# Dilated attention on sorted queries and keys, HGRN2 scores with row halves in turn, routing tile by tile: a change to a hybrid decoder layer on one Trainium2 core

## The chip, the cores and the metric

The kernel runs on one core of a Trainium2 chip. The core has five engines that run their own instruction streams: TensorE (PE in the profile, its weight loads PEld), VectorE (DVE), ScalarE (ACT), GpSimd (POOL) and SyncE (SP), which issues most of the transfers. They meet by semaphores only. The metric is the device time of one execution, in microseconds, lower is better.

## What is computed

One layer of a decoder trunk on 512 tokens of width 1024, all in f32. The first half is a token mixer: one wide input projection feeds four branches (a Mamba-2 scan, dilated attention, differential attention, an HGRN2 recurrence), whose outputs are merged with sigmoid gates. The second half routes each token to two of 64 experts. The parts that the change touches:

```python
DIL_PAIRS = ((128, 1), (512, 4), (2048, 16))      # (window, dilation) of head groups 0, 1, 2
# dilated attention of a group: queries and keys are taken with a stride of dil
def to_sub(t):
    return t.reshape(b, sub_len, dil, DIL_HPG, dh).transpose(0, 2, 1, 3, 4).reshape(b * dil, sub_len, DIL_HPG, dh)
...
sc = jnp.einsum("nbqhd,nbkhd->nbhqk", qb, kb).astype(jnp.float32) * (dh ** -0.5)

# HGRN2, inside a chunk
attn = jnp.einsum("bhik,bhjk,bhijk->bhij", qi, ki, decay)
o_intra = jnp.einsum("bhij,bhjv->bhiv", attn, vi)

# routing: best group, then the top two experts of it
_, idx = lax.top_k(jnp.where(in_group, sel, MASK_VALUE), TOP_K)
wts = jnp.take_along_axis(scores, idx, axis=-1)
wts = wts / jnp.sum(wts, axis=-1, keepdims=True)
```

## The kernel before

The program is written by hand, one stream per engine, and the order of each stream is the order of its code. `T` is 512 tokens in `NT` = 4 tiles of 128. TensorE works through the projection (`project`, output tiles of 8 products of 128x512), and between the small products of the branches it is given output tiles or merge tiles (`emit`, `FILL`) to fill its time. ScalarE copies each output out of the two banks `proj_ps` (`drain`), VectorE multiplies and adds the merge tiles (`add_in`).

**HGRN2 (L840 to L853).** The scores inside a chunk are built on eight levels, each a set of 32 products with 64 rows of contraction: for each of 4 token tiles `i` and both row halves `s` of the array, 4 products `n` go to a bank of their own (`bank[q % 6]`). VectorE picks each bank by a mask (`pick`, L1513, semaphore `hg_pick`), and then scales the operands of the next level (L1531, L1532, `hg_scaled`), for which TensorE waits. From level 1 on a merge tile (L721, L726) stands ahead of each level on TensorE.

**Dilated attention (L883 to L921).** For each group `g` TensorE projects queries, keys and values (12 output tiles), waits for ScalarE's copies of all of them (`proj_out`), and issues the scores: four blocks of four 128x128 products in groups 1 and 2, four of four and four of three in group 0. `tokens_of` (L83) gives the operands: 128 tokens next to each other in group 0, every fourth token in groups 1 and 2. VectorE masks a block and takes its maximum (L1568, L1570, `dl_masked`), ScalarE takes the exponentials (L1222). ScalarE copies the queries of the next group over those of this one once the scores of this one are done (`dl_score`). The values are read much later, by L919.

**Routing (L975 to L1001, L1620 to L1725).** After the output projection VectorE normalizes tile after tile (`norm_tile`), TensorE transposes it (L948), VectorE and ScalarE copy it out (`h2T_out`), TensorE multiplies it by the router (L956, `routed`), and ScalarE takes the sigmoid of all four tiles at once (`scored`). VectorE finds the best group and the two experts (`best8`, `top8`, one-hot tiles `hot`), and releases `hot_ready`. TensorE counts rows per expert and ranks them (L981 to L986, `ranked`), VectorE rounds the counts up to blocks, TensorE and VectorE find the end of each expert's blocks (`ends_done`, `ended_ready`) and from them the expert of each block (`blk_exp`, L1708). `n_pairs` and `blk_exp` both raise `plan_ready`; SP waits for 2 and then issues the weights of the first two pairs of blocks (L496, L501). The rank of each row goes on into a list of rows (`list_terms`, `list_ready`), by which GpSimd gathers the tokens (L590). The expert loop then runs over 23 pairs of blocks; SP loads weights two pairs ahead, and waits for the products of an older pair (`gu_done`, `down_done`) before it reuses their place.

## Time and profile before

| | us |
|---|---|
| median of three runs | 1671.86 |
| the three runs | 1678.08, 1671.86, 1670.19 |
| the profiled execution | 1676.51 |
| its span in the trace | 1674.8 |
| TensorE busy | 1464.6 (87%) |
| VectorE busy | 425.6 (25%) |
| ScalarE busy | 321.2 (19%) |
| bytes moved | 260.20 MB |

A record of the trace is one instruction on its engine. A product in f32 is two records on TensorE, each with its weight load. The time of a matmul record is longer than the distance to the next one, since matmuls are pipelined; so distances between starts tell the pace. Idle time stands in brackets, with what released the engine.

### The profile page before, as it was taken

What the parts mean: (1) busy time and instruction counts of PE and PEld (TensorE: products, weight loads), DVE (VectorE), ACT (ScalarE), POOL (GpSimd) and SP (SyncE); (2) the same over time, 40 slices, a digit from 0 to 9 for tenths busy, and PEclk for the clock granted to TensorE, in tenths of its full rate; (3) what the DMA queues carried; (4) which work ended last, traced back from release to release, by engine and by line L of the source; (5) the groups of instructions that cost most, each with busy time, mean ns of one, the idle gap of its engine ahead of it and who ended that gap; (6) DMA issues with size and microseconds to landing.
All of it is one profiled execution on the core that took longest, in us unless ns stands there. A gap on an engine that the chain in (4) does not pass through costs nothing.

```text
span 1674.8 us, 14458 instructions
## 1 busy us (share of the span) xinstructions
PE 1464.6 (87%) x5365; PEld 735.2 (44%) x5365; DVE 425.6 (25%) x847; ACT 321.2 (19%) x620; POOL 79.8 (5%) x146
## 2 busy tenths in 40 slices
PE   5999998887899999999999999999956778787872
PEld 2454544433445555545474655545433232232320
DVE  2003335333355664202010033111350101101014
ACT  3013122222263322103011031001111010101011
POOL 2000000000000000000000010000002111111110
PEclk9989999989899999999999999999967999999996
DMA  9013222112312112112121122223009999999974
GB/s 353 26 62 140 101 101 101 50 51 101 123 41 76 39 39 88 51 61 90 51 101 50 47 69 76 88 76 107 26 26 407 424 425 425 424 422 398 404 323 157
DMA packets 91571, 260.20 MB, mean 155 GB/s; under 512 B 10128, under 2 KB 35968, under 8 KB 73856
## 3 DMA queue, kind: packets, MB, share of 16 engines
q1 hardware_dynamic: 83152, 248.82, 38.3%
q0 software_dynamic: 7456, 8.51, 1.5%
q10 hardware_dynamic: 912, 2.16, 0.3%
q8 instruction: 36, 0.59, 0.1%
q14 instruction: 15, 0.12, 0.0%
HBM read 260.98 MB, written 16.30 MB: 166 GB/s over the span
## 4 chain that ended last, share of the span: by engine, by line
PE 73%; DMA 18%; DVE 4%; ACT 2%; issue 1%; SPq 1%; ACTq 0%; DVEq 0%; POOL 0%; POOLq 0%
PE proj_ps L704 19%; DMA w_ring<-in_w_expert_up 15%; PE proj_ps L721 13%; PE proj_ps L701 12%; PE proj_ps L726 7%; PE bank L1022 6%; PE bank L972 3%; PE bank L851 2%; DMA w_ring<-in_w_in 1%; PE bank L897 1%; PE proj_ps L630 1%; PE bank L799 1%; PE bank L818 1%; SPq L496 1%; PE bank L919 1%
## 5 line engine op out<-in xcount | busy, mean ns | idle before, releaser
L704 PE MATMUL proj_ps<-hT,w_ring 128*128 128x512 f32 x736 | 328.2, 606 | 2.5 <-DMA w_ring<-in_w_in 2.5
L721 PE MATMUL proj_ps<-hT,w_ring 128*128 128x512 f32 x512 | 227.9, 598 | 0.9 <-DVE branchT L1601 0.9
L704 PEld LDWEIGHTS proj_ps<-hT,w_ring 128*128 128x128 f32 x736 | 142.2, 195 | 181.2 <-issue 177.6
L701 PE MATMUL proj_ps<-w_ring,hT 128*128 128x512 f32 x448 | 199.6, 605 | 5.9 <-DMA w_ring<-in_w_in 3.6
L721 PEld LDWEIGHTS proj_ps<-hT,w_ring 128*128 128x128 f32 x512 | 96.8, 192 | 117.1 <-issue 114.9
L701 PEld LDWEIGHTS proj_ps<-w_ring,hT 128*128 128x128 f32 x448 | 101.3, 228 | 101.8 <-issue 79.5
L1022 PE MATMUL bank<-w_ring,arena 128*64 128x512 f32 x384 | 93.2, 642 | 25.1 <-DMA w_ring<-in_w_expert_up 23.9
L726 PE MATMUL proj_ps<-branchT,w_ring 128*128 128x512 f32 x256 | 115.1, 592 | 0.0
L1094 ACT ACTIVATE arena<-proj_ps 128x512 f32<-128x512 f32 x70 | 41.5, 593 | 360.6 <-PE proj_ps L704 227.7
L1022 PE MATMUL bank<-hT,arena 128*64 128x512 f32 x176 | 84.5, 636 | 21.2 <-DMA branchT<-in_w_expert_up 21.2
L1022 PE MATMUL bank<-branchT,arena 128*64 128x512 f32 x176 | 84.5, 637 | 0.0
L726 PEld LDWEIGHTS proj_ps<-branchT,w_ring 128*128 128x128 f32 x256 | 48.6, 190 | 61.2 <-issue 61.2
L1022 PEld LDWEIGHTS bank<-w_ring,arena 128*64 128x64 f32 x384 | 29.3, 147 | 88.6 <-issue 86.6
L1729 DVE TENSOR_TENSOR arena<-arena,bank 128x256 f32<-128x256 f32 x23 | 9.7, 421 | 229.4 <-ACT arena L1278 229.4
L1278 ACT ACTIVATE arena<-bank 128x256 f32<-128x256 f32 x23 | 8.8, 383 | 307.7 <-PE bank L1022 307.7
L1090 ACT ACTIVATE arena<-proj_ps 128x512 f32<-128x512 f32 x32 | 19.1, 597 | 234.0 <-PE proj_ps L721 234.0
L1469 DVE TENSOR_TENSOR arena<-arena,proj_ps 128x512 f32<-128x512 f32 x32 | 22.0, 687 | 151.6 <-PE proj_ps L726 151.3
L1735 DVE TENSOR_TENSOR arena<-bank,arena 128x512 f32<-128x512 f32 x46 | 31.8, 691 | 110.9 <-PE bank L1037 110.9
L1022 PEld LDWEIGHTS bank<-hT,arena 128*64 128x64 f32 x176 | 24.8, 146 | 78.6 <-issue 75.4
L1037 PE MATMUL bank<-arena 128*64 128x512 f32 x192 | 43.8, 598 | 15.1 <-ACT arena L1281 14.0
L972 PE MATMUL bank<-w_ring,arena 128*128 128x512 f32 x128 | 55.4, 592 | 0.0
L1037 PE MATMUL bank<-branchT,arena 128*64 128x512 f32 x176 | 40.2, 598 | 13.8 <-ACT arena L1281 11.5
(380 smaller groups left out, 1348.0 us busy)
## 6 DMA issues: line engine op xcount, KB each, us to landing
w_ring<-in_w_in SPq DMA_DIRECT2D x18, 2048.0 KB, 7.4
w_ring<-in_w_expert_gate SPq DMA_DIRECT2D x24, 1024.0 KB, 12.3
w_ring<-in_w_expert_up SPq DMA_DIRECT2D x24, 1024.0 KB, 16.5
arena<-in_w_expert_down SPq DMA_DIRECT2D x24, 1024.0 KB, 18.4
branchT<-in_w_expert_down SPq DMA_DIRECT2D x22, 1024.0 KB, 21.7
w_ring<-in_w_ada SPq DMA_DIRECT2D x10, 2048.0 KB, 8.8
w_ring<-in_w_in SPq DMA_DIRECT2D x16, 1024.0 KB, 4.9
hT<-in_w_expert_gate SPq DMA_DIRECT2D x11, 1024.0 KB, 11.6
```

The lines of the kernel that those rows point to most:

```text
L701: mm = pe.matmul(ps[:], tokens_of(hT[:, k, :], TOKEN_MAJOR[name], m), w[:, k, :], start=(k == 0), stop=(k == KD - 1))
L704: mm = pe.matmul(ps[:], w[:, k, P * m:P * m + P], hT[:, k, :], start=(k == 0), stop=(k == KD - 1))
L721: mm = pe.matmul(proj_ps[0][:], g_slot[slot][:, k, c0:c0 + P], hT[:, k, :], start=(k == 0), stop=(k == KD - 1))
L726: mm = pe.matmul(proj_ps[1][:], m_slot[slot][:, k, c0:c0 + P], branchT[:, b * KB + k, :], start=(k == 0), stop=(k == KB - 1))
L851: mm = pe.matmul(bank[q % 6][:, P * n:P * n + P], keys[64 * s:64 * s + 64, n, P * i:P * i + P], queries[64 * s:64 * s + 64, n, P * i:P * i ...
L972: mm = pe.matmul(bank[4 + o % 2][:], merged[:, k, P * i:P * i + P], w_slot[n % 2][:, k, :], start=(k == 0), stop=(k == KD - 1))
L1022: mm = pe.matmul(GU_BANK[s % 2][BLK * a:BLK * a + BLK, :], xgT[s % 2][:, k, BLK * a:BLK * a + BLK], w_wide[2 * (s % 2) + a][:, :, k, :], s ...
L1037: mm = pe.matmul(bank[4 + half][BLK * a:BLK * a + BLK, :], hidT[:, j, BLK * a:BLK * a + BLK], w_down[2 * (s % 2) + a][:, j, 512 * half:512 ...
L1090: act.activation(gate_sb[:, m % 2, :], proj_ps[0][:], ACT.Sigmoid).then_inc(gate_out, 1)
L1094: act.activation(dst, proj_ps[o % 2][:, 0:dst.shape[-1]], ACT.Copy).then_inc(proj_out, 1)
L1469: d(dve.tensor_tensor(gate_sb[:, t % 2, :], gate_sb[:, t % 2, :], proj_ps[1][:], ALU.mult), merge_mul)
L1735: dve.tensor_tensor(yb[s][:, c], bank[4 + half][:], bc_gate2[:, c], ALU.mult).then_inc(y_ready, 1)
```

## The change

Five edits. (1) ScalarE copies queries and keys of groups 1 and 2 out of PSUM with a stride of four tokens and writes them sorted by the token's residue; the scores then read 128 neighbours. (2) The scores of a group wait for the copies of its keys, not for those of its values. (3) In HGRN2 the two row halves alternate product by product; both banks of a pair are waited for together. (4) Sigmoid and choice of experts run for tiles 0 to 2 first and for tile 3 after. (5) The counts come first on TensorE, with a semaphore of their own (`counted`), the expert list comes ahead of the rank arithmetic on VectorE, and the weights of the two experts (`pair_s`) are computed after the row list.

```diff
+        RESIDUES = ("q_b1", "k_b1", "q_b2", "k_b2")
...
                 for i in range(NT):
-                    for s in range(2):
-                        q = 8 * lv + 2 * i + s
-                        if q >= 6:
-                            pe.wait_ge(hg_pick, q - 5)
-                        for n in range(NT):
-                            mm = pe.matmul(bank[q % 6][:, P * n:P * n + P], keys[64 * s:64 * s + 64, n, P * i:P * i + P],
+                    q = 8 * lv + 2 * i
+                    if q >= 6:
+                        pe.wait_ge(hg_pick, q - 4)
+                    for n in range(NT):
+                        for s in range(2):
+                            mm = pe.matmul(bank[(q + s) % 6][:, P * n:P * n + P], keys[64 * s:64 * s + 64, n, P * i:P * i + P],
                                            queries[64 * s:64 * s + 64, n, P * i:P * i + P], start=True, stop=True)
-                        mm.then_inc(hg_score, 1)
+                            if n == NT - 1:
+                                mm.then_inc(hg_score, 1)
...
-                pe.wait_ge(proj_out, out_ready(f"v_b{g}"))
+                pe.wait_ge(proj_out, out_ready(f"k_b{g}"))
...
-                        mm = pe.matmul(bank[n % 4][:, P * c_:P * c_ + P], tokens_of(dl_q[:, j, :], g, a),
-                                       tokens_of(dl_k[:, j, :], g, a - 1 if prev else a), start=True, stop=True)
+                        key = a - 1 if prev else a
+                        mm = pe.matmul(bank[n % 4][:, P * c_:P * c_ + P], dl_q[:, j, P * a:P * a + P],
+                                       dl_k[:, j, P * key:P * key + P], start=True, stop=True)
...
+                        if name in RESIDUES:
+                            src, dst = src.rearrange("p (i r) -> p r i", r=4), dst.rearrange("p (r i) -> p r i", r=4)
+                        act.activation(dst, src, ACT.Copy).then_inc(proj_out, 1)
...
             sum_squares(3)
+            score(slice(0, NT - 1))
             h2T_out(3)
-            act.wait_ge(routed, NT)
-            act.activation(scores, bank[2][:, 0:NT * N_EXP].rearrange("p (i e) -> p i e", i=NT), ACT.Sigmoid).then_inc(scored, 1)
+            score(slice(NT - 1, NT))
...
+            early, late = slice(0, NT - 1), slice(NT - 1, NT)
+            group_scores(early)
             h2T_out(3)
...
+            choose(early)
+            group_scores(late)
+            choose(late)
             d(dve.memset(endc[:], 0.0))
...
-            dve.wait_ge(ranked, 1)
+            dve.wait_ge(counted, 1)
```

`group_scores` and `choose` hold the instructions of before, for the tiles that they are given:

```python
def group_scores(tiles):
    dve.wait_ge(scored, 1 if tiles.start == 0 else 2)
    n, own = tiles.stop - tiles.start, range(tiles.start, tiles.stop)
    d(dve.tensor_tensor(sel[:, tiles, :], scores[:, tiles, :], over(bc[:, B_RB:B_RB + N_EXP], n), ALU.add))
    for i in own:
        for g in range(GROUPS):
            (d if (i, g) == (own[-1], GROUPS - 1) else d.free)(dve.max(best8[:, GROUPS * i + g, :], sel[:, i, 8 * g:8 * g + 8]))
```

TensorE in the second HGRN2 level, from its first product, before; the bank's number tells the half (even banks take row half 0, odd ones half 1), and a row stands for as many products as it ends with:

```order
L851 MATMUL bank2<-arena 128x128 [waits hg_pick,hg_scaled]
L851 MATMUL bank2<-arena 128x128 x3
L851 MATMUL bank3<-arena 128x128 [waits hg_pick]
L851 MATMUL bank3<-arena 128x128 x3
L851 MATMUL bank4<-arena 128x128 [waits hg_pick]
```

The same place now:

```order
L852 MATMUL bank2<-arena 128x128 [waits hg_pick,hg_scaled]
L852 MATMUL bank3<-arena 128x128
L852 MATMUL bank2<-arena 128x128
L852 MATMUL bank3<-arena 128x128
L852 MATMUL bank2<-arena 128x128
L852 MATMUL bank3<-arena 128x128
L852 MATMUL bank2<-arena 128x128
L852 MATMUL bank3<-arena 128x128
L852 MATMUL bank4<-arena 128x128 [waits hg_pick]
```

The four products of a bank no longer stand together; those of its partner stand between them, and every second bank has lost its own wait.

TensorE from `hot_ready` to the row list, before; `ones` sums over the partitions, `upper_strict` makes the ranks, `nbc` are the blocks per expert:

```order
L981 MATMUL bank<-arena,upper_strict 128x256 [waits hot_ready]
L983 MATMUL bank<-arena,ones 128x192
L985 MATMUL bank<-arena,ones 128x64
L986 MATMUL bank<-ones,arena 64x1
L988 MATMUL bank<-nbc,upper 64x1 [waits nbc_ready]
L990 MATMUL bank<-arena,ones 1x80 [waits ended_ready]
L995 MATMUL bank<-arena 128x88 [waits list_terms]
```

Now:

```order
L984 MATMUL bank<-ones,arena 64x1 [waits hot_ready]
L985 MATMUL bank<-arena,ones 128x64
L986 MATMUL bank<-arena,upper_strict 128x256
L988 MATMUL bank<-arena,ones 128x192
L991 MATMUL bank<-nbc,upper 64x1 [waits nbc_ready]
L993 MATMUL bank<-arena,ones 1x80 [waits ended_ready]
L998 MATMUL bank<-arena 128x88 [waits list_terms]
```

The two counts stand ahead of the two rank products, which now lie between the counts and the block ends.

VectorE from the end of the last one-hot sums to the expert of each block, before (the row with `x80` that reads a bank is `blk_exp`):

```order
L1692 SCALAR_TENSOR_TENSOR arena<-ones,arena 128x64 [waits dve_order]
L1693 TENSOR_SCALAR n_pairs_f<-arena 1x1 [waits dve_order]
L1694 TENSOR_SCALAR n_pairs<-n_pairs_f 1x1 [waits dve_order]
L1697 COPY endc<-bank 64x1 [waits ends_done,plan_ready]
L1698 TENSOR_SCALAR arena<-iota_blk,endc 64x80 [waits dve_order]
L1700 TENSOR_TENSOR arena<-arena 128x64 [waits ended_ready]
L1701 TENSOR_SCALAR arena<-arena 128x64 [waits dve_order]
L1703 TENSOR_TENSOR arena<-bank,arena 128x256 [waits dve_order]
...
L1708 TENSOR_SCALAR arena<-bank 1x80 [waits owners_done,dve_order]
```

Now:

```order
L1712 SCALAR_TENSOR_TENSOR arena<-ones,arena 128x64 [waits dve_order]
L1715 COPY endc<-bank 64x1 [waits ends_done,dve_order]
L1716 TENSOR_SCALAR arena<-iota_blk,endc 64x80 [waits dve_order]
L1717 TENSOR_SCALAR n_pairs_f<-arena 1x1 [waits ended_ready]
L1718 TENSOR_SCALAR n_pairs<-n_pairs_f 1x1 [waits dve_order]
L1720 TENSOR_SCALAR arena<-bank 1x80 [waits owners_done,plan_ready]
L1722 TENSOR_TENSOR arena<-arena 128x64 [waits plan_ready]
L1723 TENSOR_SCALAR arena<-arena 128x64 [waits dve_order]
L1726 TENSOR_TENSOR arena<-bank,arena 128x256 [waits ranked,dve_order]
```

The owners (`blk_exp`) stand right behind the list of ended blocks, and the pair count between them; the rank arithmetic, five larger instructions and two small ones, comes after.

## Rows read from the trace of the kernel before

**Rows 1.** The page, chain that ended last, share of the span by engine.

```profile
PE 73%; DMA 18%; DVE 4%; ACT 2%; issue 1%; SPq 1%; ACTq 0%; DVEq 0%; POOL 0%; POOLq 0%
```

**Rows 2.** Timeline of TensorE, HGRN2: start, duration, engine, line, tiles, count.

```profile
536.86 5.04 PE L851 MATMUL bank<-arena 64*128 64x128 f32 x64
541.82 7.13 PE L721 MATMUL proj_ps<-hT,w_ring 128*128 128x512 f32 x16
...
552.32 5.03 PE L851 MATMUL bank<-arena 64*128 64x128 f32 x64
```

**Rows 3.** Busy by window, L851 alone; records in flight in brackets.

```profile
537.25:537.26 0.01, 0.01 (x2) 0.01 (x2) 1.00 0.00 0
538.20:538.21 0.01, 0.01 (x5) 0.01 (x4) 1.00 0.29 102
```

**Rows 4.** Timeline of VectorE, levels 1 and 4 of HGRN2.

```profile
538.25 5.00 DVE L1513 COPY_PREDICATED arena<-level_mask,bank 128x512 f32<-128x512 uint32 x8
...
544.42 1.22 DVE L1532 TENSOR_TENSOR arena<-arena 128x1024 f32<-128x1024 f32 x1
...
584.90 5.00 DVE L1513 COPY_PREDICATED arena<-level_mask,bank 128x512 f32<-128x512 uint32 x8
```

**Rows 5.** Line L897 alone: duration in ns, least/median/most.

```profile
L897 PEld LDWEIGHTS bank<-arena x120: 186/330/333, 779.1 to 968.3; 128*128 128x128 f32 x120
L897 PE MATMUL bank<-arena x120: 275/415/601, 779.1 to 968.5; 128*128 128x128 f32 x120
```

**Rows 6.** Timeline of TensorE, dilated scores of groups 0 and 1.

```profile
779.07 5.06 PE L897 MATMUL bank<-arena 128*128 128x128 f32 x42 [0.69 <-ACT arena L1094]
...
870.04 7.90 PE L897 MATMUL bank<-arena 128*128 128x128 f32 x32 [0.69 <-ACT arena L1094]
```

**Rows 7.** Timeline of ScalarE, one copy out of the projection.

```profile
862.52 0.60 ACT L1094 ACTIVATE arena<-proj_ps 128x512 f32<-128x512 f32 x1 [6.27 <-PE proj_ps L701]
```

**Rows 8.** Timeline of TensorE, routing.

```profile
1233.01 3.67 PE L956 MATMUL bank<-arena,hT 128*128 128x64 f32 x16 [0.85 <-DVE hT L1629]
1246.46 1.22 PE L981 MATMUL bank<-arena,upper_strict 128*128 128x256 f32 x2 [9.79 <-DVE arena L1675]
...
1248.12 0.53 PE L985 MATMUL bank<-arena,ones 128*128 128x64 f32 x2
1248.58 0.37 PE L986 MATMUL bank<-ones,arena 128*64 128x1 f32 x2
1249.58 0.37 PE L988 MATMUL bank<-nbc,upper 64*64 64x1 f32 x2 [0.63 <-DVE nbc L1690]
1250.96 0.42 PE L990 MATMUL bank<-arena,ones 64*1 64x80 f32 x2 [1.01 <-DVE arena L1698]
```

**Rows 9.** Timeline of VectorE, routing.

```profile
1228.90 1.22 DVE L1625 TENSOR_TENSOR branchT<-branchT,arena 128x1024 f32<-128x1024 f32 x1
1232.26 0.69 DVE L1629 COPY hT<-bank 128x512 f32<-128x512 f32 x1 [2.13 <-PE bank L948]
...
1237.66 2.27 DVE L1651 MAX8 arena<-arena 128x8 f32<-128x8 f32 x32
...
1245.67 0.74 DVE L1675 TENSOR_TENSOR arena<-arena 128x64 f32<-128x64 f32 x3
...
1253.71 0.23 DVE L1708 TENSOR_SCALAR arena<-bank 1x80 uint32<-1x80 f32 x1
```

**Rows 10.** Busy by window, VectorE alone, the choice of experts.

```profile
1237.20:1246.44 9.24, 8.62 (x70) 0.50 0.00 0
```

**Rows 11.** Busy by window, expert loop: PE, PEld, DVE, ACT, POOL, clock, DMA share, GB/s.

```profile
1310.00:1640.00 330.00, 259.33 (x1176) 97.98 (x1176) 36.48 (x61) 36.65 (x84) 48.61 (x80) 0.96 0.96 397
```

**Rows 12.** Timeline of SP's queue, the first expert weights.

```profile
1256.16 0.37 SPq L496 DMA_DIRECT2D w_ring<-in_w_expert_gate  x1
```

**Rows 13.** The chain, in order of time: the first gather and pair 0's products.

```profile
1262.98 7.70 DMA arena<-h_rows,pair_tok
...
1274.03 8.66 PE bank L1022 x32
```

More of the change, by code:

```diff
@@ L980, in _ @@
             pe.wait_ge(hot_ready, 1)
+            pe.matmul(bank[5][0:N_EXP, 0:1], hot_sum[:, NT - 1, :], ones[:, 0:1], start=True, stop=True)
+            pe.matmul(bank[4][:, 0:N_EXP], ones[:], hot_sum[:, NT - 1, :], start=True, stop=True).then_inc(counted, 1)
             pe.matmul(bank[3][:, 0:NT * N_EXP], upper_strict[:], both_hot[:].rearrange("p i e -> p (i e)"), start=True, stop=False,
@@ L983, in _ @@
             pe.matmul(bank[3][:, N_EXP:NT * N_EXP], ones[:], hot_sum[:, 0:NT - 1, :].rearrange("p i e -> p (i e)"), start=False, stop=True,
[L984 to L986 removed]
+                      skip_group_check=True).then_inc(ranked, 1)
             pe.wait_ge(nbc_ready, 1)
@@ L1260, in _, with score @@
                 h2T_out(i)
+            def score(tiles):
+                act.wait_ge(routed, tiles.stop)
+                act.activation(scores[:, tiles, :], bank[2][:, N_EXP * tiles.start:N_EXP * tiles.stop].rearrange("p (i e) -> p i e", e=N_EXP),
+                               ACT.Sigmoid).then_inc(scored, 1)
             sum_squares(3)
+            score(slice(0, NT - 1))
             h2T_out(3)
-            act.wait_ge(routed, NT)
-            act.activation(scores, bank[2][:, 0:NT * N_EXP].rearrange("p (i e) -> p i e", i=NT), ACT.Sigmoid).then_inc(scored, 1)
+            score(slice(NT - 1, NT))
             act.wait_ge(plan_ready, 2)
@@ L1672, in _ @@
-            d(dve.tensor_tensor(both_hot[:], hot[0], hot[1], ALU.add))
-            d(dve.tensor_copy(hot_sum[:, 0, :], both_hot[:, 0, :]))
-            for i in range(1, NT):
-                d(dve.tensor_tensor(hot_sum[:, i, :], hot_sum[:, i - 1, :], both_hot[:, i, :], ALU.add), hot_ready if i == NT - 1 else None)
-            for s in range(2):
-                d(dve.tensor_tensor(picked[:], hot[s], scores, ALU.mult))
-                d(dve.tensor_reduce(pair_s[:, :, s], picked[:], AX_X, ALU.add))
@@ new lines, in choose @@
+            def choose(tiles):
+                n, own = tiles.stop - tiles.start, range(tiles.start, tiles.stop)
+                last_tile = lambda i: d if i == own[-1] else d.free
+                best = best8[:].rearrange("p (i g) m -> p i g m", i=NT)
+                d(dve.tensor_tensor(grp_score[:, tiles, :], best[:, tiles, :, 0], best[:, tiles, :, 1], ALU.add))
+                for i in own:
+                    last_tile(i)(dve.max(top8[:, i, :], grp_score[:, i, :]))
+                for i in own:
+                    last_tile(i)(dve.max_index(top_i[:, i, :], top8[:, i, :], grp_score[:, i, :]))
+                d(dve.tensor_copy(top_f[:, tiles, :], top_i[:, tiles, :]))
+                d(dve.tensor_tensor(grp_pen[:, tiles, :], over(iota_grp[:], n), along(top_f[:, tiles, 0], GROUPS), ALU.not_equal))
+                d(dve.tensor_scalar(grp_pen[:, tiles, :], grp_pen[:, tiles, :], NEG, None, ALU.mult))
+                groups = sel[:, tiles, :].rearrange("p i (g e) -> p (i g) e", g=GROUPS)
+                d(dve.tensor_tensor(groups, groups, along(grp_pen[:, tiles, :].rearrange("p i g -> p (i g)"), 8), ALU.add))
+                for i in own:
+                    last_tile(i)(dve.max(top8[:, i, :], sel[:, i, :]))
+                for i in own:
+                    last_tile(i)(dve.max_index(top_i[:, i, :], top8[:, i, :], sel[:, i, :]))
+                d(dve.tensor_copy(top_f[:, tiles, :], top_i[:, tiles, :]))
+                for s in range(2):
+                    (d if s else d.free)(dve.tensor_tensor(hot[s][:, tiles, :], over(iota_exp[:], n), along(top_f[:, tiles, s], N_EXP), ALU.is_equal))
+                d(dve.tensor_tensor(both_hot[:, tiles, :], hot[0][:, tiles, :], hot[1][:, tiles, :], ALU.add))
+                for i in own:
+                    if i == 0:
+                        d(dve.tensor_copy(hot_sum[:, 0, :], both_hot[:, 0, :]))
+                    else:
+                        d(dve.tensor_tensor(hot_sum[:, i, :], hot_sum[:, i - 1, :], both_hot[:, i, :], ALU.add), hot_ready if i == NT - 1 else None)
@@ L1722, in _ @@
             d(dve.tensor_scalar(row_list[:, LIST_PAIR:2 * LIST_PAIR], bank[2][:, LIST_PAIR:2 * LIST_PAIR], 2.0 * T, None, ALU.add), list_ready)
+            for s in range(2):
+                d(dve.tensor_tensor(picked[:], hot[s], scores, ALU.mult))
+                d(dve.tensor_reduce(pair_s[:, :, s], picked[:], AX_X, ALU.add))
+            d(dve.tensor_reduce(pair_z, pair_s, AX_X, ALU.add))
+            d(dve.reciprocal(pair_z, pair_z))
+            d(dve.tensor_tensor(pair_s, pair_s, along(pair_z, 2), ALU.mult))
             n_valid = dve.value_load(n_pairs[0:1, 0:1], min_val=MIN_PAIRS, max_val=N_PAIR)
```

46 lines of the change are left out of this document (9 added, 37 removed).

## The prediction

> **What bounds the kernel now.** First the chain of waits, for which engine holds the end [rows 1]: TensorE has 73% of it and DMA 18%. So I cut the span in two. Up to about 1227 us, the mixers, the merges and the output projection, TensorE runs almost without a gap, and whatever shortens its own work or its few waits there moves all that follows. From about 1256 us the expert weights stream with DMA at a share of 0.96 [rows 11]; that stretch has a fixed length and moves as a whole with its first issue. Between them lies the routing, where VectorE and short dependent steps hold the end and TensorE idles up to 9.79 us [rows 8]. The edits touch all three, so I sum three shifts: HGRN2 scores, dilated scores, routing.
>
> **HGRN2 scores: row halves in turn.** Each of the eight levels issues 32 products, 64 records (an f32 product is two), in 8 banks of 8 records. Read the level that starts at 536.86: scores, then 15.46 us after that start the next level [rows 2]. Its records start over 4.76 us (5.04 less the last record's 0.27), 74 ns each. Two samples of 10 ns [rows 3] tell why: two records in flight while one half runs alone, five when a bank of the other half is also under way. So the halves already run beside each other, but only where a bank ends and the next begins. One half alone goes at the 112 ns of the contiguous 128-column products (42 records of group 0 in 5.06 us, less 0.28 for the last one and 0.1 for the first load, over 41 steps, 0.114) [rows 6]. With halves alternating product by product both stay fed: 112/2 = 56 ns, 64 x 56 = 3.59 us, 0.1 for the first load, 3.69. I keep 56 since the second sample shows both halves moving at their own pace, weight loads included.
>
> Is VectorE in the way? The last bank pair now waits for two picks instead of one, `hg_pick` q-4. The picks begin 1.39 us after the level's scores (538.25 against 536.86) and take 0.61 each, so the second ends at 1.39 + 0.61 + 0.71 = 2.7, just before the pair is due at 0.1 + 3 x 0.9 = 2.8: levels 1 to 3 come down from 4.76 to 3.7, 1.06 each. From level 4 on the picks begin at 1.66 (584.90 against 536.86 + 3 x 15.46 = 583.24) [rows 4]: the pair starts at 3.04, with 0.1 for a load that isn't ahead, and ends at 4.04: 0.72 each. Level 0, whose picks begin late, already waits for the second pick and loses 0.1. Sum 3 x 1.06 + 4 x 0.72 - 0.1 = **5.9 us**. Cover: queued behind the scores on TensorE stands a merge tile of over 10 us, and the next level's scores wait for the scaling that ends at 545.6, 6.7 us before they start [rows 2, 4]; with levels 1.1 us shorter 5.6 us are left. Bounds: 0 (no new overlap) and 8 x 1.07 = 8.6 (no pick ever late).
>
> The 74 ns of today's level [rows 2] don't tell whether issue allows 56. The Trainium skill, "TensorE: Matmul & The Clock Gate", section "Wait — 56ns, not 53.3ns?", has the sequencer spend about 62 ns on each matmul when the hardware doesn't decode it; by that estimate the whole sum would be some 1.5 us smaller.
>
> **Dilated scores: sorted queries and keys.** One source line serves the three groups and its records fall in two kinds: weight loads of 186 ns at least and 330 in the middle, matmuls of 275 and 415 [rows 5]. Group 0 reads contiguous tokens, groups 1 and 2 every fourth. Group 1's 32 records take 7.90 us (235 each), group 0's 0.114 each [rows 6]. Group 2 repeats group 1. After the edit all are of the quick kind: 32 x (0.235 - 0.112) = 3.95, and 0.1 for the first load, 4.05 per group, **8.1 us**. Within a group there are as many banks as products of four, so nothing waits for VectorE; what was 1.9 us per bank on TensorE becomes VectorE's 1.4 and ScalarE's 1.6, which run beside the next projection.
>
> What it adds: 16 ScalarE copies read PSUM at a stride. No row shows that access, so I bound it: from the contiguous copy's 0.60 us [rows 7] up to 6.87, its pace beside the projections, since it has 6.27 us of idle before it and TensorE needs the bank only one output later. Within that the cost is zero; beyond it, sixteen times the excess. The Trainium skill, "SBUF — State Buffer", puts lines of 8 bytes in PSUM and a penalty on strided access; doubled copies would still be hidden.
>
> **Scores wait for the keys alone.** Before each group TensorE idles 0.69 us for ScalarE's copy of the last value tile [rows 6]; where nothing is waited for, records overlap by 0.07 (the modelled end of the record before against the next start). 0.76 x 3 = **2.3 us**. Behind that wait are queued only the scores; VectorE's masks and ScalarE's exponentials wait for them in idle time. The values are used only after the merges, tens of microseconds later.
>
> **Routing by tile.** Before, all four tiles are routed on VectorE between 1237.2 and 1246.4, 9.2 us [rows 9, 10], after the last projection of the router (1233.01, 3.67 us) [rows 8]. Now three tiles go first. Their group scores (24 of 32 maxima, 2.27 x 3/4 = 1.7, and one sum, about 0.35) start when the last norm ends at 1230.1 and end at 1232.2, when the copy of the last tile starts anyway (1232.26) [rows 9]: free. The sigmoid for them sits in ScalarE's idle time. Then `choose` for three tiles beside the router projection: of the 9.2 us, 2.7 are group scores; the other 6.5 shrink to 5.3 (half of them scales with tiles, half is fixed). 1232.95 + 5.3 = 1238.3, later than the last sigmoid (about 1237.1). The last tile costs 13 small steps at 0.25 or less [rows 9], 2.75, and a quarter of the per-tile instructions, 1.2: 4.0. `hot_ready` at 1242.3 instead of 1246.4: **4.1 us**. Bounds 2 and 5.
>
> **Counts first, expert list first.** From `hot_ready` to the block owners (end of L1708 at 1253.94) pass 7.5 us. TensorE now counts first: two column records (0.37) and two of 64 columns (0.46) [rows 8], ready about 1.0 after `hot_ready`, not 2.5. The ranks, 1.66 us (1246.46 to 1248.12) [rows 8], now stand ahead of the block ends on TensorE, so `ends_done` comes at about 3.0, not 3.5; this is where part of the gain is lost. VectorE no longer has `pair_s` and the pair count ahead of them and takes them at 3.1; the list of ended blocks, TensorE's 0.42 for the owners [rows 8], L1708's 0.23 [rows 9] and the hand-overs end at 4.35, with no rank work between. 7.55 - 4.35 = **3.2 us**; bounds 1.5 and 4.5. `pair_s` moves behind the row list, where VectorE waits for the first pair (from 1274.03) [rows 13], and is wanted at the very end: nothing.
>
> SP waits for `plan_ready` 2, reads registers, and issues the first weights 2.2 us after the owners [rows 12]: 1256.16 becomes 1248.8. The gather of rows gains less (4.1 + 0.7 = 4.8). Does DMA then run dry? It carries two pairs ahead, 12.6 MB, at 397 GB/s 32 us [rows 11], to about 1281 or later; the third pair is issued when pair 0's first products end, 1274.03 + 8.66 = 1282.7 [rows 13], less 4.8, 1277.9. It stays full, so the stream moves by the full 4.1 + 3.2 = **7.3 us**.
>
> **The sum.** 5.9 + 8.1 + 2.3 + 7.3 = 23.6 us. The profiled execution took 1676.51 us with a span of 1674.8: 1652.9 on its own basis. It lies 4.65 above the median of the three runs, so against the median 1671.86: **1648.3 us**.
>
> **Rivals.**
> 1. The halves gain little. Today's level may run at the limit of issue rather than of the halves. Halfway, at 65 ns, a level takes 4.2 us and the term falls to 3.6: 1650.6; at 74 ns it is 0: 1654.2. For it: overlap is shown only where a bank ends [rows 3], never for a whole level. Against: five records in flight at such a point. Chances 0.12 and 0.06.
> 2. The gather sets the start. It takes 7.70 us with the weights already streaming [rows 13] and now begins deeper in their stream. If DMA drains before pair 0 ends, the stream moves by 4.8 at most, and less where the gather slows: 1650.8 to 1655. For it: the margin is only 3 us. Chance 0.12.
> 3. Slower. Alternating halves end the overlap, and each change of half costs an empty array. Place: the 64 records of a level. Price: 64 x 0.112 = 7.2 us, plus the difference between a record and its pace, 0.27 - 0.11 = 0.16, at 31 changes, 5.0; 12.2 against 4.76, 7.4 x 8 = 59 us, 1713. It decides from the point where a level takes 7.0: with no overlap and no penalty the kernel stands at about 1673, no change. Against: five records in flight [rows 3]. Chance 0.03, and 0.02 for the point of no change.
> 4. The scores are slow for another reason than the stride, and the copies are paid for nothing: 1656.4. Group 0 on the same line speaks against it [rows 5, 6]. Chance 0.03.
>
> My forecast has 0.62.
>
> **How the numbers follow.** Terms at their bounds: halves 3 to 8, dilated scores 9.5 to 11 with the wait, routing 4 to 9. That gives 1644 to 1655; single executions of the kernel before spread over 8 us (1670.19 to 1678.08), so I put 1641 to 1658, which takes in rivals 1, 2 and 4 and leaves out 3. A measurement of this kernel tells about 0.5%, 8.4 us, from no change. Faster by more: 0.95; within: 0.02; slower: 0.03.
>
> **What would show it.** Levels of 3.7 and 4.0 us in TensorE's timeline, 14.4 to 14.8 us apart. All records of the score line at 186 and 275 ns, groups 1 and 2 at 3.8 us, no 0.69 us idle before them. ScalarE's copies of q and k longer, perhaps, with no wait on TensorE behind them. The three-tile group scores ahead of the last h2T copy, `hot_ready` about 9.3 us after the router projection of the last tile starts instead of 13.4, the owners 4.3 after it, and the first weights 2.2 after them. A gap in DMA between 25 and 35 us after the first weights, or a level as long as before, would prove me wrong.

## The result, and the profile after

| | before | changed |
|---|---|---|
| median, us | 1671.24 (4 runs, 1670.19 to 1678.08) | 1651.78 (4 runs, 1646.35 to 1655.61) |
| profiled execution | 1676.51, span 1674.8 | 1654.82, span 1653.1 |

The ratio is 0.9873, 95% interval 0.983 to 0.9915: 1.27%, or 21.2 us, faster; the two medians differ by 19.5 us. The prediction was 1648.3 with a range of 1641 to 1658, so the time lies 3.5 us above it and inside the range.

Read the changed trace by the same stages, always as the distance between two landmarks of one trace. TensorE's timeline, HGRN2, answers to [rows 2]:

```profile
538.04 3.95 PE L852 MATMUL bank<-arena 64*128 64x128 f32 x64
541.92 7.13 PE L722 MATMUL proj_ps<-hT,w_ring 128*128 128x512 f32 x16
...
552.41 3.95 PE L852 MATMUL bank<-arena 64*128 64x128 f32 x64
...
581.17 4.20 PE L852 MATMUL bank<-arena 64*128 64x128 f32 x64
```

A level takes 3.95 instead of 5.04 us, from the first start to the last 3.68; the level at 581.17 and those behind it take 4.20 (3.93, or 3.94). Levels follow each other by 14.37 instead of 15.46, from the fifth on by 14.6. From the first HGRN2 product to the last: 113.54 before, 106.98 now, **6.56 us** less.

Dilated scores, the same view, to [rows 6]:

```profile
772.69 4.95 PE L900 MATMUL bank<-arena 128*128 128x128 f32 x42
...
862.72 3.73 PE L900 MATMUL bank<-arena 128*128 128x128 f32 x32
...
948.69 3.73 PE L900 MATMUL bank<-arena 128*128 128x128 f32 x32
```

Line L900 alone, to [rows 5] (ns, least/median/most), and ScalarE's copies of group 1's first queries and keys, now at a stride of four, to [rows 7]:

```profile
L900 PEld LDWEIGHTS bank<-arena x120: 186/192/192, 772.3 to 952.0; 128*128 128x128 f32 x120
L900 PE MATMUL bank<-arena x120: 272/275/377, 772.7 to 952.1; 128*128 128x128 f32 x120
```

```profile
L1100 ACT ACTIVATE arena<-proj_ps x4: 598/598/598, 835.4 to 856.0; 128x512 f32<-128x512 f32 x4
```

Only the quick kind of record is left, the idle of 0.69 us before each group is gone, and the strided copy takes 598 ns against 597 contiguous. From the last HGRN2 score to the first product of L909 (L906 before), which stands behind the dilated scores and a few merge tiles, pass 11.13 us less.

Routing, VectorE and then TensorE, to [rows 9] and [rows 8]:

```profile
1213.65 0.36 DVE L1661 TENSOR_TENSOR arena<-arena,bc 128x192 f32<-128x192 f32 x1
1214.05 1.73 DVE L1664 MAX8 arena<-arena 128x8 f32<-128x8 f32 x24
1215.81 0.69 DVE L1641 COPY hT<-bank 128x512 f32<-128x512 f32 x1
1216.42 0.19 DVE L1671 TENSOR_TENSOR small<-arena 128x24 f32<-128x24 f32 x1
...
1221.81 0.23 DVE L1661 TENSOR_TENSOR arena<-arena,bc 128x64 f32<-128x64 f32 x1
...
1225.76 0.23 DVE L1694 TENSOR_TENSOR arena<-arena 128x64 f32<-128x64 f32 x1
...
1230.06 0.23 DVE L1720 TENSOR_SCALAR arena<-bank 1x80 uint32<-1x80 f32 x1 [0.23 <-PE bank L993]
```

```profile
1216.56 3.67 PE L959 MATMUL bank<-arena,hT 128*128 128x64 f32 x16 [0.91 <-DVE hT L1641]
1226.04 0.37 PE L984 MATMUL bank<-ones,arena 128*64 128x1 f32 x2 [5.81 <-DVE arena L1694]
1226.34 0.69 PE L985 MATMUL bank<-arena,ones 128*128 128x64 f32 x2
1226.81 1.17 PE L986 MATMUL bank<-arena,upper_strict 128*128 128x256 f32 x2
1227.77 0.85 PE L988 MATMUL bank<-arena,ones 128*128 128x192 f32 x2
1228.55 0.37 PE L991 MATMUL bank<-nbc,upper 64*64 64x1 f32 x2
1229.52 0.42 PE L993 MATMUL bank<-arena,ones 64*1 64x80 f32 x2 [0.60 <-DVE arena L1716]
```

The 24 maxima of tiles 0 to 2 end just as the last copy is due; they hold it up by 0.05 us. From the router products of tile 3 to the last one-hot sum pass 9.42 us instead of 13.40, from there to the end of the expert list 4.31. SP's queue, to [rows 12]:

```profile
1232.49 0.37 SPq L497 DMA_DIRECT2D w_ring<-in_w_expert_gate  x1
```

The first weights come 23.67 us earlier in the span than before, of which 16.51 were there at the output projection already; routing gave **7.16**. The stages that the change touches gave 6.56 + 11.13 + 7.16 = 24.85 us. The spans differ by 21.7. The rest was lost in stretches whose code is the same in both kernels, and the section on the prediction puts them in a table.

### The profile page after: what moved, and what is told of

Same layout as the page of the kernel before. It is cut to its first block, busy times and chain, and to the rows that moved or that the text cites. A ratio compares the mean times of both kernels' runs of the same rounds, so it can differ in the third digit from the quotient of the medians.

```text
span 1653.1 us, 14471 instructions
## 1 busy us (share of the span) xinstructions
PE 1449.1 (88%) x5365; PEld 718.6 (43%) x5365; DVE 427.8 (26%) x857; ACT 320.8 (19%) x621; POOL 80.1 (5%) x146
## 4 chain that ended last, share of the span: by engine, by line
PE 74%; DMA 16%; DVE 5%; ACT 2%; issue 1%; SPq 1%; ACTq 0%; DVEq 0%; POOL 0%; POOLq 0%
PE proj_ps L705 20%; DMA w_ring<-in_w_expert_up 14%; PE proj_ps L722 14%; PE proj_ps L702 12%; PE proj_ps L727 7%; PE bank L1025 6%; PE bank L975 3%; DMA w_ring<-in_w_in 1%; PE bank L852 1%; PE proj_ps L631 1%; PE bank L800 1%; PE bank L922 1%; PE bank L819 1%; SPq L497 1%; PE proj_ps L698 1%
## 5 line engine op out<-in xcount | busy, mean ns | idle before, releaser
L1025 PE MATMUL bank<-w_ring,arena 128*64 128x512 f32 x384 | 100.1, 681 | 29.1 <-DMA w_ring<-in_w_expert_up 27.8
L1025 PE MATMUL bank<-hT,arena 128*64 128x512 f32 x176 | 79.4, 605 | 13.5 <-DMA branchT<-in_w_expert_up 13.5
L1025 PE MATMUL bank<-branchT,arena 128*64 128x512 f32 x176 | 79.5, 605 | 0.0
L1040 PE MATMUL bank<-branchT,arena 128*64 128x512 f32 x176 | 40.2, 598 | 13.8 <-ACT arena L1293 11.5
```

Of the source, the lines that this page charges most:

```text
L1025: mm = pe.matmul(GU_BANK[s % 2][BLK * a:BLK * a + BLK, :], xgT[s % 2][:, k, BLK * a:BLK * a + BLK], w_wide[2 * (s % 2) + a][:, :, k, :], s ...
L1040: mm = pe.matmul(bank[4 + half][BLK * a:BLK * a + BLK, :], hidT[:, j, BLK * a:BLK * a + BLK], w_down[2 * (s % 2) + a][:, j, 512 * half:512 ...
```

## The experiments

All are variants of the changed kernel. What counts in each is the distance between two landmarks of its own trace, against the same distance in the changed kernel's. Most ran once, and a single whole time says little here: wait_values took 1654.99 us, queries_unsorted 1656.14, keys_unsorted 1657.52, tiles_together 1654.17 and ranks_first 1652.91, while the changed kernel alone spread from 1646.35 to 1655.61.

**halves_apart.** HGRN2 in the old order.

```diff
-                    q = 8 * lv + 2 * i
-                    if q >= 6:
-                        pe.wait_ge(hg_pick, q - 4)
-                    for n in range(NT):
-                        for s in range(2):
+                    for s in range(2):
+                        q = 8 * lv + 2 * i + s
+                        if q >= 6:
+                            pe.wait_ge(hg_pick, q - 5)
+                        for n in range(NT):
```

> The changed kernel with the HGRN2 products in the old order (bank by bank, one half after the other, each bank with its own wait), all else as changed. Theory: the new order alone shortened the levels; levels 1 to 3 go back from 3.68 us (first to last start) to 4.76, levels 4 to 7 from 3.93 to 4.76, the time from the first HGRN2 product to the first of dilated attention grows by 6.6 us and the whole by 6 to 7 us. Rival (the shift in HGRN2 came from somewhere else, such as the waits on the scaling): levels stay near 3.7 and 3.9, and the whole grows by less than 2 us.

TensorE's timeline, the second level:

```profile
531.19 5.04 PE L852 MATMUL bank<-arena 64*128 64x128 f32 x64
```

Levels of 5.04 us are back, and HGRN2 is 6.56 us longer, to the hundredth what the change had taken. The whole: 1654.40 us median, ratio to before 0.9888 (0.9862 to 0.9914). This median is only 2.6 above the changed kernel's, less than expected; the lowest times, 1653.04 and 1646.35, differ by 6.7. Why medians of four blur this is told below.

**banks_in_turn.** Banks alternate, but both are computed from row half 0; the products of the odd banks are the wrong ones.

```diff
-                            mm = pe.matmul(bank[(q + s) % 6][:, P * n:P * n + P], keys[64 * s:64 * s + 64, n, P * i:P * i + P],
-                                           queries[64 * s:64 * s + 64, n, P * i:P * i + P], start=True, stop=True)
+                            mm = pe.matmul(bank[(q + s) % 6][:, P * n:P * n + P], keys[0:64, n, P * i:P * i + P],
+                                           queries[0:64, n, P * i:P * i + P], start=True, stop=True)
```

> The changed kernel, but both banks of a pair are computed from row half 0 (rows 0 to 63), so banks alternate and halves do not; the odd banks hold the wrong half's products. Theory (two row halves run side by side): with one half alone the pace is that of a single product after another, 64 x 112 ns, so a level takes 7.1 us and the eight levels together 25 to 27 us more than now. Rival (alternating banks is what helps, for instance because two products in a row into one bank wait for each other): levels stay at 3.7 to 3.9.

The second level again:

```profile
534.43 7.41 PE L852 MATMUL bank<-arena 64*128 64x128 f32 x64
```

7.41 less the last record is 7.14, 112 ns a record, and HGRN2 is 25.0 us longer. So it is the halves that run beside each other; alternating banks alone brings nothing, and with one half alone the overlap that the old order had at each change of bank is lost too. The one execution took 1672.62 us.

**half_width, half_load, half_both.** What sets the 112 ns of one half? Each leaves out a part of every score block: 64 columns streamed instead of 128 (queries), 64 loaded (keys), or both, as here.

```diff
-                            mm = pe.matmul(bank[(q + s) % 6][:, P * n:P * n + P], keys[64 * s:64 * s + 64, n, P * i:P * i + P],
-                                           queries[64 * s:64 * s + 64, n, P * i:P * i + P], start=True, stop=True)
+                            mm = pe.matmul(bank[(q + s) % 6][0:64, P * n:P * n + 64], keys[64 * s:64 * s + 64, n, P * i:P * i + 64],
+                                           queries[64 * s:64 * s + 64, n, P * i:P * i + 64], start=True, stop=True)
```

> The changed kernel, but each HGRN2 score product streams 64 columns instead of 128; half of each score block is left out. It asks what sets today's 58.4 ns per record. Theory A (issue or the weight load sets it): a level stays at 3.4 to 3.7 us. Theory B (columns set it: 112/2 = 56 ns): the pace falls to 30 to 45 ns, a level from 1 to 3 to 2 to 2.8 us, unless the waits on VectorE's picks hold it, which would then show as idle before the seventh bank.

> HGRN2 score products with 128 columns streamed and 64 loaded (half of each block; the rest is left out). Theory (the longer of load and stream): the stream of 128 still takes 112 ns, pairs start every 112 ns as now. Rival (the load alone sets the pace): pairs every 56 to 70 ns. Rival (fixed price for each pair): 112 here as well, and also in the run with both halved.

> HGRN2 score products with 64 columns streamed and 64 columns loaded (a quarter of each block; the rest is left out). With 64 columns streamed and 128 loaded, both halves still started once in 112 ns. Theory (the pace of a half is the longer of load and stream): both are halved, pairs start every 56 to 70 ns, 35 a record, and a level is held by VectorE's picks at 2.7 us after its start, 3.0 to 3.5 us in all. Rival (a fixed price of 112 ns for each pair, issue or other): pairs at 112 ns, a level as now.

TensorE's timeline, one level each, in this order:

```profile
533.84 3.89 PE L852 MATMUL bank<-arena 64*128 64x64 f32 x64
```

```profile
537.82 3.87 PE L852 MATMUL bank<-arena 64*64 64x128 f32 x64
```

```profile
534.80 1.61 PE L852 MATMUL bank<-arena 64*64 64x64 f32 x48
537.57 0.68 PE L852 MATMUL bank<-arena 64*64 64x64 f32 x16 [1.15 <-DVE arena L1525]
```

The starts of single records in these traces show more. In the changed kernel they come in pairs, one of each half 7 ns apart, and pairs follow by 112 ns. Halving the stream leaves that at 112, halving the load at 109, halving both brings it to 58. So a half's pace is the longer of its load and its stream, here nearly as long as each other; half_width alone would have read as a limit of issue. It isn't one: with both halved a record starts every 29 ns. With both halved the last bank pair waits 1.15 us for VectorE, until 2.77 after the level's start. In the changed kernel the same wait, with the load that it uncovers, costs 0.11 us in each of levels 1 to 3 and 0.36 in 4 to 7 (the gaps around it are 111 and 207 ns, or 362 and 207, where elsewhere 105 ns lie between a pair and the next): 1.8 us in all. The picks are the next limit. The whole times of half_width and half_both (1662.37 and 1660.20 us) can't be compared, since their experts fill 24 pairs of blocks instead of 23; half_load, with 23, took 1650.77.

**wait_values.** The scores wait for the values again.

```diff
-                pe.wait_ge(proj_out, out_ready(f"k_b{g}"))
+                pe.wait_ge(proj_out, out_ready(f"v_b{g}"))
```

> The changed kernel, with the dilated scores waiting for the copies of the values again. The prediction put this wait at 0.76 us a group, 2.3 in all; the two traces show the scores start about 1.0 us earlier in each group. Theory: the start of the scores moves 0.95 to 1.0 us later in each of the three groups, 2.9 in all, and idle of 0.69 us stands before them again. Rival (part of the 1.0 is something else): 0.76 a group.

Group 0 starts 0.86 us later against the last HGRN2 score, groups 1 and 2 start 0.94 and 0.96 later against the start of the group before, and 0.1 follows group 2: 2.86 in all. That is near the theory and above the rival's 0.76, though group 0 falls short of 0.95. TensorE's timeline:

```profile
864.06 3.84 PE L900 MATMUL bank<-arena 128*128 128x128 f32 x32 [0.69 <-ACT arena L1100]
```

The group itself is also 0.11 us longer behind the wait (3.84 against 3.73), its first load no longer lying beside the projection's last product. So a group pays 0.86 before its start and 0.1 after it, and 0.76 was too little for the first of these.

**unsorted, queries_unsorted, keys_unsorted.** Both operands, or one, in token order and read at a stride of four.

```diff
-        RESIDUES = ("q_b1", "k_b1", "q_b2", "k_b2")
+        RESIDUES = ("k_b1", "k_b2")
...
-                        mm = pe.matmul(bank[n % 4][:, P * c_:P * c_ + P], dl_q[:, j, P * a:P * a + P],
+                        mm = pe.matmul(bank[n % 4][:, P * c_:P * c_ + P], tokens_of(dl_q[:, j, :], g, a),
                                        dl_k[:, j, P * key:P * key + P], start=True, stop=True)
```

The diff is that of queries_unsorted.

> The changed kernel, with the queries and keys of groups 1 and 2 copied in token order again and read at a stride of four by the scores. Theory: the stride is what made the scores slow; groups 1 and 2 go from 3.6 us (first to last start) to 7.6, the whole by 8 us. Rival: the scores stay near 3.6 us since something else changed their pace; the whole moves by less than 1 us.

> Only the queries (the operand that is loaded as weights) are in token order and read at a stride of four; the keys stay sorted. Each of the two strided operands had its own longer record before (weight load 330 ns against 186, product 415 against 275). Theory: the load sets the pace; loads at 330 ns, products at 275, and a group's 32 records take 6.5 to 7.6 us. Rival: the moving operand sets it; the group stays at 3.6 to 4.5 us, the longer load lies beside the product before.

> Only the keys (the moving operand) are in token order and read at a stride of four; the queries stay sorted. Theory (the load sets the pace): loads at 186 ns, products at 415, a group at 3.6 to 4.5 us. Rival (the moving operand sets it): 7 to 7.6 us a group. Both paid: each alone gives about 5.5.

TensorE's timeline, group 1 with both unsorted:

```profile
862.21 7.62 PE L900 MATMUL bank<-arena 128*128 128x128 f32 x32
```

Group 1's records, first with the queries unsorted (the loaded operand), then with the keys (the streamed one):

```profile
L900 PEld LDWEIGHTS bank<-arena x32: 308/330/331, 856.6 to 864.1; 128*128 128x128 f32 x32
L900 PE MATMUL bank<-arena x32: 273/397/397, 857.1 to 864.2; 128*128 128x128 f32 x32
```

```profile
L900 PEld LDWEIGHTS bank<-arena x32: 190/208/208, 859.3 to 866.5; 128*128 128x128 f32 x32
L900 PE MATMUL bank<-arena x32: 388/405/406, 859.7 to 866.7; 128*128 128x128 f32 x32
```

A group takes 7.62 us with both unsorted, 7.50 with the queries alone, 7.42 with the keys alone, against 3.73. From the first of group 1 to the first product behind group 2 the three are 7.76, 7.54 and 7.36 us longer. For the queries the theory's 6.5 to 7.6 us came, for the keys the rival's 7 to 7.6; so neither the load nor the stream sets the pace by itself, each stride alone costs nearly all. It is the rule of the halves again: the longer of load and stream sets the pace, and the two strides cost nearly the same. Sorting one operand would have been wasted. The whole of unsorted: 1656.25 us median, ratio to before 0.989 (0.9872 to 0.9909), 4.5 us above the changed kernel's median where 8 were expected.

**tiles_together.** Sigmoid and choice for four tiles at once.

```diff
-            group_scores(early)
             h2T_out(3)
-            choose(early)
-            group_scores(late)
-            choose(late)
+            group_scores(slice(0, NT))
+            choose(slice(0, NT))
```

> The changed kernel, with sigmoid and choice of experts for all four tiles at once again, counts and expert list still first. Theory: the time from the router products of the last tile to the end of the one-hot sums goes back from 9.42 us to 13.4, and everything behind it moves 4.0 us later, the expert stream too. Rival (the stream waits for something else than the first weights): pair 3 and the end move by less than 3 us.

VectorE then stands idle before the sum, and the one-hot sums come 3.93 us later against the last norm:

```profile
1217.04 0.43 DVE L1661 TENSOR_TENSOR arena<-arena,bc 128x256 f32<-128x256 f32 x1 [4.25 <-ACT arena L1270]
1217.49 2.27 DVE L1664 MAX8 arena<-arena 128x8 f32<-128x8 f32 x32
```

The first weights are 3.95 later, the first products of pair 3 of the expert loop 3.42; the section on the prediction says where the 0.5 between them comes from.

**ranks_first.** The fifth edit undone (as in the code before).

```diff
-            pe.matmul(bank[5][0:N_EXP, 0:1], hot_sum[:, NT - 1, :], ones[:, 0:1], start=True, stop=True)
-            pe.matmul(bank[4][:, 0:N_EXP], ones[:], hot_sum[:, NT - 1, :], start=True, stop=True).then_inc(counted, 1)
...
+            pe.matmul(bank[4][:, 0:N_EXP], ones[:], hot_sum[:, NT - 1, :], start=True, stop=True)
+            pe.matmul(bank[5][0:N_EXP, 0:1], hot_sum[:, NT - 1, :], ones[:, 0:1], start=True, stop=True).then_inc(ranked, 1)
...
-            dve.wait_ge(counted, 1)
+            dve.wait_ge(ranked, 1)
```

> The changed kernel with the fifth edit undone: ranks ahead of the counts on TensorE, pair_s and the pair count ahead on VectorE, the expert list after the rank arithmetic; routing by tile stays. Theory: from the end of the one-hot sums to the start of blk_exp pass 7.3 us again instead of 4.1, the first weights and pair 3 come 3.2 us later against the one-hot sums, but the row list comes only 0.2 to 0.5 later. Rival (the gather of rows, not the weights, sets the expert stream): pair 3 moves by less than 1 us.

TensorE's timeline and SP's queue:

```profile
1221.09 1.22 PE L984 MATMUL bank<-arena,upper_strict 128*128 128x256 f32 x2 [5.80 <-DVE arena L1694]
...
1225.84 0.42 PE L993 MATMUL bank<-arena,ones 64*1 64x80 f32 x2 [1.27 <-DVE arena L1724]
```

```profile
1231.04 0.37 SPq L497 DMA_DIRECT2D w_ring<-in_w_expert_gate  x1
```

From the products that `hot_ready` releases to the first weights pass 9.95 us instead of 6.45. Against the one-hot sums the row list comes 0.50 us later, the first weights 3.49, and pair 3 3.28. The first products of pair 0 come 0.33 earlier, as the first gather took 7.80 us instead of 8.36; why is not shown. So the stream follows the first weights and hardly the gather: pair 3 moved by 3.28 us, not by less than 1.

**two_moves.** A version meant to be faster: the block ends between the two rank products, and ScalarE takes VectorE's last copy.

```diff
+            pe.wait_ge(nbc_ready, 1)
+            pe.matmul(bank[5][0:N_EXP, 0:1], upper[0:N_EXP, 0:N_EXP], nbc[:, 0:1], start=True, stop=True).then_inc(ends_done, 1)
             pe.matmul(bank[3][:, N_EXP:NT * N_EXP], ones[:], hot_sum[:, 0:NT - 1, :].rearrange("p i e -> p (i e)"), start=False, stop=True,
                       skip_group_check=True).then_inc(ranked, 1)
-            pe.wait_ge(nbc_ready, 1)
-            pe.matmul(bank[5][0:N_EXP, 0:1], upper[0:N_EXP, 0:N_EXP], nbc[:, 0:1], start=True, stop=True).then_inc(ends_done, 1)
...
             h2T_out(3)
+            act.activation(h2T[:, 0:4, 3 * P:4 * P], bank[0][:].rearrange("p (k t) -> p k t", k=4), ACT.Copy).then_inc(h2T_ready, 1)
...
             group_scores(early)
-            h2T_out(3)
```

> The changed kernel with two more moves. (a) The block ends on TensorE stand between the two rank products instead of behind both; they now start 0.96 us after the rounded counts are ready. (b) ScalarE copies out both halves of the last transposed tile, VectorE goes straight on with the choice for tiles 0 to 2. Theory: from the one-hot sums to blk_exp 0.75 us less, and the one-hot sums of the last tile 0.6 us earlier against the last norm; pair 3 and the end 1.35 us earlier, 1650.4 against the 1651.8 of the changed kernel, too little for the whole time to show but clear in the distances. Rival (the sigmoid of the last tile, now 0.4 us later, holds VectorE): (b) gives nothing, 0.75 in all.

TensorE's timeline:

```profile
1219.20 1.17 PE L986 MATMUL bank<-arena,upper_strict 128*128 128x256 f32 x2
1220.30 0.37 PE L989 MATMUL bank<-nbc,upper 64*64 64x1 f32 x2
1220.60 1.01 PE L990 MATMUL bank<-arena,ones 128*128 128x192 f32 x2
1221.54 0.42 PE L993 MATMUL bank<-arena,ones 64*1 64x80 f32 x2
```

The copy gave its 0.60 us. The block ends gave 0.35 on the first weights, not 0.75: they start 0.33 after the rounded counts, but the owners (L993), ready to start at about 1221.25, now stand behind the second rank product. The first weights come 0.95 earlier, pair 3 0.80. The whole took 1645.66 us median (5 runs, 1643.99 to 1646.38), ratio to before 0.9842 (0.9829 to 0.9855). This beats the kernel before; its interval overlaps the changed kernel's, so that it beats that one too rests on the distances within the traces. They explain 0.80 us, while the medians lie 6.1 apart: of the 10.8 us between the two profiled executions 7.0 stand before the first HGRN2 product (515.03 against 522.03) and 1.7 in the last pair, which neither move touches.

## Why the prediction was right, and where not

| term, us | predicted | changed against before | undone alone |
|---|---|---|---|
| HGRN2 halves | 5.9 | 6.56 | 6.56 |
| sorted queries and keys | 8.1 | 11.13 with the wait | 7.76 |
| scores wait for keys alone | 2.3 | | 2.86 |
| routing by tile | 4.1 | 3.98 | 3.95 |
| counts and expert list first | 3.2 | 3.24 | 3.49 |
| sum | 23.6 | 24.85 | 24.62 |

The rows of the third column add up to 24.91; 0.05 less is left, since the maxima hold up the last copy. The terms add up: undone one at a time they come to nearly the same as all together (the two on the dilated scores to 10.6 against 11.1, the last to 3.5 against 3.2). Of the 0.5 on the dilated scores 0.34 is the first load of groups 1 and 2, which at a stride costs 0.28 a group behind the wait (7.90 against 7.62) and sorted 0.11 (3.84 against 3.73); the rest stands in projections between them. The 11.13 lies just above the prediction's bound of 11.

- **Halves.** The mechanism held: two halves at 112 ns each, beside each other, and picks that hold the last bank pair. The term was 0.7 too small, of which 0.06 is its sum, 5.96 put down as 5.9. Levels 1 to 3 came at 3.68 as worked out (3.7); levels 4 to 7 at 3.93 or 3.94, not 4.04 (the last pair starts at 3.05 as worked out, 3.04, and from there to the last record's start pass 0.89, the late load included), and level 0 lost nothing (5.31 in both traces) where 0.1 was charged. The first rival, a limit of issue, is refuted by the 29 ns of half_both. By the Trainium skill, "TensorE: Matmul & The Clock Gate", section "Wait — 56ns, not 53.3ns?", some 62 ns go to each matmul when the hardware doesn't decode it. These traces show no such price: records start every 56 ns on average with whole products and every 29 with quarters.
- **Sorted operands.** The mechanism held: group 1 took 3.73 us, and sorting alone is worth 3.88 a group (7.76 for two), close to 32 x (0.235 - 0.112). The 0.1 for the first load, which the prediction added here, belongs to the wait. ScalarE's strided reads lay at the very bottom of the bounds, 598 ns. By the Trainium skill, "SBUF — State Buffer", section "Door 1: The DMA port swizzle", "any non-contiguous PSUM access pattern significantly slows down matmuls"; no matmul reads PSUM here, and ScalarE's copy shows no such price at this stride.
- **The wait** was mis-sized: 0.96 a group instead of 0.76. The overlap of records, 0.07, that the prediction added to the idle of 0.69 was not all that a group gets back: the first load, 0.1, came back with it.
- **Routing.** The steps came nearly as timed: group scores nearly free (0.05), 5.35 us for three tiles (5.3), 9.42 to the one-hot sums (9.3), the list 4.31 after them (4.35), the weights 2.2 after that. What missed was the gather: 4.8 us earlier by the prediction, while it started 3.96 and its products 3.30 earlier. VectorE's rank arithmetic, now behind the block owners, begins 5.0 us after the one-hot sums, no sooner than before (L1703 before, then L1726 changed), and the gather itself took 8.36 us instead of 7.70.

```profile
1251.42 0.42 DVE L1703 TENSOR_TENSOR arena<-bank,arena 128x256 f32<-128x256 f32 x1
```

```profile
1231.02 0.42 DVE L1726 TENSOR_TENSOR arena<-bank,arena 128x256 f32<-128x256 f32 x1 [0.24 <-DVE arena L1723]
```

- **The second rival** came in part. Pair 0's products release the third pair's weights, and these were issued 30.8 us after the first ones, against 26.7 before. DMA stayed full almost all the time, but not quite. Here are TensorE's windows from 28 to 38 us after the first weights, before and then changed (length, busy PE, clock, DMA share, GB/s):

```profile
1284.16:1294.16 10.00, 8.87 (x42) 1.00 1.01 426
```

```profile
1260.49:1270.49 10.00, 8.81 (x46) 1.00 0.98 404
```

Within that window the rate fell to 344 and 328 GB/s in the two microseconds from 1264.49 on. 404 instead of 426 GB/s over 10 us is an estimated 0.5 us of stream. The same window has 424 GB/s in tiles_together, 428 in ranks_first and 402 in two_moves; so undoing an edit of the routing moved pair 3 by less than the first weights. The price was 0.5 and not the 2.5 of the rival, but whoever brings the first weights still further forward has to bring the gather with them.
- **The slower rival** (overlap ends, 1713 us) fell with the first level. Its levels of 7.1 us came only in banks_in_turn, where the pace is that of one half, and the one execution of it stood at 1672.62, the rival's point of no change. The price for an empty array at each change of half showed nowhere: records of the two halves start 7 ns apart.

The step that failed is the last one, from the sum to the time: that the rest of the program would keep its time. The sum itself was 1.25 us too small (24.85 against 23.6), and the rest lost 3.16; the two errors point opposite ways, so a part of the closeness is luck. On the basis of the profiled executions 1652.9 was forecast and 1654.82 came; the other 1.6 of the 3.5 us is how far a profiled execution lies above its median, 4.65 before and 3.04 changed. The changed execution's way from 24.85 us to 21.7:

| stretch, the same code in both | us |
|---|---|
| up to HGRN2's first product | -1.18 |
| first weights to pair 3 | -0.44 |
| pair 3 to the last pair | +0.52 |
| gate and up products of the last pair | -1.69 |
| after it, to the end | -0.37 |

The second row is the dip in DMA's rate told above, so it is a side effect of the change. The fourth row by windows over the last pair's products, before and then changed (length, busy TensorE, clock, DMA share, GB/s):

```profile
1629.41:1636.50 7.09, 7.09 (x33) 1.00 0.08 24
```

```profile
1605.66:1614.44 8.78, 8.78 (x33) 0.81 0.06 20
```

The same 32 products take 7.09 us at a granted clock of 1.00 (2.4 GHz) and 8.78 at a mean of 0.81, a part of them at 1.2 GHz and the rest at 2.4. Such drops come in other pairs too, where DMA sets the pace and nothing waits for the products at once: in the kernel before one fell into the pair ahead of the last one, with DMA at a share of 1.00:

```profile
1614.00:1622.80 8.80, 8.80 (x33) 0.81 1.00 416
```

The last pair has no transfer to hide it. Nothing shows that the change brought the drop there: five of the fourteen traces have it, and nine do not.

## What to carry to other kernels

Products on different row halves of TensorE ran beside each other all the time only when the order of issue alternated between them; putting them in turn costs nothing but a shared wait, and then what empties the banks is the next limit. Before sorting or halving an operand, look at its partner: here the slower of load and stream set the pace, so both had to be made fast or neither was worth it. Where weights stream at full DMA share, look for what stands ahead of their first issue and move everything else behind it, but watch how far the first products fall behind the first weights. Compare executions by distances inside their traces, since unchanged code moves by several microseconds.

## What the runs showed of the hardware

The stretch from the first projection product (39.4) to the first HGRN2 product (520.9), the same code in all fourteen traces, took three lengths: 475.4 to 476.0 us in six of them, 478.0 to 478.6 in three, 481.5 to 482.1 in five, the kernel before and the changed one among these. Here are the windows over that stretch in the changed kernel and in halves_apart (length; busy PE, PEld, DVE, ACT, POOL; clock; DMA share; GB/s):

```profile
39.98:522.03 482.05, 436.80 (x1396) 214.71 (x1397) 148.42 (x345) 123.93 (x221) 3.51 (x1) 0.93 0.23 81
```

```profile
39.76:515.18 475.42, 430.44 (x1396) 211.92 (x1396) 148.35 (x345) 123.90 (x221) 3.51 (x1) 0.94 0.24 82
```

The number of instructions and the work of the other engines are the same; TensorE's products take 6.4 us more, at a mean granted clock of 0.93 against 0.94: a larger part of the stretch ran at the lower of the two levels, 1.2 GHz. And the last pair took 8.78 us in five traces and 7.09 (7.04 once) in nine. Together that is up to 8.4 us, about as much as single executions spread (before 7.9, changed 9.3), and enough for medians of four to show 2.6 us for an edit worth 6.6. What chooses between the lengths stays open.
